# Latent attention's exact scores: one float32 product replaced by three rounded products, on one core

### Which function is being tuned?

```python
def _attend_blocks(q, k, v):          # q 1x512x16x96, k 1x768x16x96, v 1x768x16x64
    B, S, H, Dq = q.shape
    nb = S // Q_BLOCK
    qb = q.reshape(B, nb, Q_BLOCK, H, Dq).transpose(1, 0, 2, 3, 4)
    scale = QK_HEAD_DIM ** -0.5
    def one(qblk):
        s = jnp.einsum('bqhd,bkhd->bhqk', qblk, k, preferred_element_type=jnp.float32) * scale
        p = jax.nn.softmax(s, axis=-1).astype(v.dtype)
        return jnp.einsum('bhqk,bkhv->bqhv', p, v)
    o = lax.map(one, qb)
    return o.transpose(1, 0, 2, 3, 4).reshape(B, S, H * V_HEAD_DIM)
```

### What does the change do?

Each block of exact scores becomes three float32r products that add up in the same bank: the keys' rest (keys minus rounded keys) by the rounded queries, the rounded keys by the queries' rest, and the rounded keys by the rounded queries, which now carry the row of maxima and the row of ones (97 rows). The product of the two rests is left out. GpSimd makes the keys' rest of the next head ahead of a head's sums; VectorE makes the queries' rest behind a head's first maximum. The wait for the row of maxima moves behind the first two products of a head. The rounded copies have three slots where they had two, the staged ones two where they had four, and the sums of exponentials move into memory that this frees. The diff, whole:

```diff
--- before.py
+++ after.py
@@ -2970,7 +2970,8 @@
 
     QB = T // P
     ROW = QK
-    SLOTS = 4
+    SLOTS = 2
+    HIGHS = 3
     TILES = HEADS // 2
     HALF = BLOCKS // 2
     RING_EXPS = 2 * BLOCKS
@@ -2978,13 +2979,14 @@
     IN_SPARE = flat.shape[1] // T
     with ExitStack() as ctx:
         sb = lambda name, shape: core.sb("attend_" + name, shape, ctx)
-        qs = spare_q.rearrange("p a t -> p (a t)").rearrange("p (s t) -> p s t", s=SLOTS)[0:QK + 1]
-        ks = sb("k", [QK + 1, SLOTS, BOTH])
+        qs = spare_q.rearrange("p a t -> p (a t)")[0:QK, 0:SLOTS * T].rearrange("p (s t) -> p s t", s=SLOTS)
+        ks = sb("k", [QK, SLOTS, BOTH])
         more_exps = sb("exps", [P, RING_EXPS - IN_SPARE, T])
-        q_rounded, k_rounded = [core.sb("attend_rounded_" + name, [QK, 2, n], ctx, F32R) for name, n in (("q", T), ("k", BOTH))]
+        q_rounded, k_rounded = [core.sb("attend_rounded_" + name, [QK + 1, HIGHS, n], ctx, F32R) for name, n in (("q", T), ("k", BOTH))]
+        q_rest, k_rest = [core.sb("attend_rest_" + name, [QK, 2, n], ctx, F32R) for name, n in (("q", T), ("k", BOTH))]
         neg = sb("neg_max", [P, QB, QK + 1])
         stat = sb("maxima", [P, 2, 2])
-        total = sb("exp_totals", [P, 2, T])
+        total = spare_q.rearrange("p a t -> p (a t)")[:, SLOTS * T:(SLOTS + 2) * T].rearrange("p (e t) -> p e t", e=2)
         inverse = spare_sums.rearrange("p a t -> p (a t)")
         ps = core.ps
         WEIGHED, SUMS = ps[6], ps[7]
@@ -2994,11 +2996,11 @@
             n = (h * BLOCKS + x) % RING_EXPS
             return flat[:, n * T:(n + 1) * T] if n < IN_SPARE else more_exps[:, n - IN_SPARE, :]
 
-        names = ("staged0", "staged1", "staged2", "staged3", "prepared", "rounded", "score_sums", "maxed", "rows_turned", "row_ready", "t_sums", "exped",
+        names = ("staged0", "staged1", "prepared", "rounded", "q_rest_ready", "k_rest_ready", "score_sums", "maxed", "rows_turned", "row_ready", "t_sums", "exped",
                  "added", "weighed", "totalled", "inverted", "o_ready", "dve_order")
-        with core.stage("mla_attend", *names) as (block, staged0, staged1, staged2, staged3, prepared, rounded, score_sums, maxed, rows_turned, row_ready,
+        with core.stage("mla_attend", *names) as (block, staged0, staged1, prepared, rounded, q_rest_ready, k_rest_ready, score_sums, maxed, rows_turned, row_ready,
                                                   t_sums, exped, added, weighed, totalled, inverted, o_ready, dve_order):
-            staged = (staged0, staged1, staged2, staged3)
+            staged = (staged0, staged1)
 
             def blocks_weighed(n):
 
@@ -3013,14 +3015,25 @@
                 for n in range(HEADS):
                     s, two, four = n % SLOTS, n % 2, n % 4
                     if n >= SLOTS:
-                        sp.wait_ge(t_sums, (n - SLOTS + 1) * BLOCKS)
+                        sp.wait_ge(q_rest_ready, n - SLOTS + 1)
+                        sp.wait_ge(k_rest_ready, n - SLOTS + 1)
                     for dst, plain, turned in ((qs, qn, qr), (ks, kn, kr)):
                         sp.dma_start(dst[0:NOPE, s, :], plain[NOPE * two:NOPE * two + NOPE, n // 2, :]).then_inc(staged[s], 16)
                         sp.dma_start(dst[NOPE:QK, s, :], turned[ROPE * four:ROPE * four + ROPE, n // 4, :]).then_inc(staged[s], 16)
 
             @block.gpsimd
             def _(pool):
+                def rest(n):
+                    pool.wait_ge(rounded, n + 1)
+                    if n >= 2:
+                        pool.wait_ge(t_sums, (n - 1) * BLOCKS)
+                    pool.tensor_tensor(k_rest[:, n % 2, :], ks[:, n % SLOTS, :], k_rounded[0:QK, n % HIGHS, :], ALU.subtract) \
+                        .then_inc(k_rest_ready, 1)
+
+                rest(0)
                 for n in range(HEADS):
+                    if n + 1 < HEADS:
+                        rest(n + 1)
                     for x in range(1, BLOCKS):
                         pool.wait_ge(exped, n * BLOCKS + x + 1)
                         if x == 1 and n >= 2:
@@ -3042,8 +3055,8 @@
                     if n or x >= 2:
                         pe.wait_ge(maxed, n * QB + x - 1)
                     for part, (lo, width) in enumerate(KEY_BANKS):
-                        last = pe.matmul(ps[2 * (x % 2) + part][:, 0:width], q_rounded[:, n % 2, x * P:(x + 1) * P],
-                                         k_rounded[:, n % 2, lo:lo + width], start=True, stop=True)
+                        last = pe.matmul(ps[2 * (x % 2) + part][:, 0:width], q_rounded[0:QK, n % HIGHS, x * P:(x + 1) * P],
+                                         k_rounded[0:QK, n % HIGHS, lo:lo + width], start=True, stop=True)
                     last.then_inc(score_sums, 1)
 
                 def turn_rows(n):
@@ -3054,11 +3067,16 @@
 
                 def exact(n, x):
                     if x == 0:
-                        pe.wait_ge(row_ready, n + 1)
+                        pe.wait_ge(k_rest_ready, n + 1)
+                        pe.wait_ge(q_rest_ready, n + 1)
                     if n or x >= 2:
                         pe.wait_ge(exped, n * BLOCKS + x - 1)
-                    s = n % SLOTS
-                    pe.matmul(ps[4 + x % 2][:, :], ks[:, s, x * P:(x + 1) * P], qs[:, s, :], start=True, stop=True).then_inc(t_sums, 1)
+                    h, r, at, bank = n % HIGHS, n % 2, slice(x * P, (x + 1) * P), ps[4 + x % 2][:, :]
+                    pe.matmul(bank, k_rest[:, r, at], q_rounded[0:QK, h, :], start=True, stop=False)
+                    pe.matmul(bank, k_rounded[0:QK, h, at], q_rest[:, r, :], start=False, stop=False)
+                    if x == 0:
+                        pe.wait_ge(row_ready, n + 1)
+                    pe.matmul(bank, k_rounded[:, h, at], q_rounded[:, h, :], start=False, stop=True).then_inc(t_sums, 1)
 
                 def weigh(p, x):
                     pe.wait_ge(exped, (2 * p + 1) * BLOCKS + x + 1)
@@ -3098,13 +3116,13 @@
                 def round_head(n, dst, src):
                     s = n % SLOTS
                     act.wait_ge(staged[s], (n // SLOTS + 1) * 64)
-                    if n >= 2:
-                        act.wait_ge(score_sums, (n - 1) * QB)
-                    return act.activation(dst[:, n % 2, :], src[0:QK, s, :], ACT.Copy)
+                    if n >= HIGHS:
+                        act.wait_ge(t_sums, (n - HIGHS + 1) * BLOCKS)
+                    return act.activation(dst[0:QK, n % HIGHS, :], src[:, s, :], ACT.Copy)
 
                 def row(n):
                     act.wait_ge(rows_turned, n + 1)
-                    act.activation(qs[ROW:ROW + 1, n % SLOTS, :], ps[0][ROW:ROW + 1, :], ACT.Copy).then_inc(row_ready, 1)
+                    act.activation(q_rounded[ROW:ROW + 1, n % HIGHS, :], ps[0][ROW:ROW + 1, :], ACT.Copy).then_inc(row_ready, 1)
 
                 def exponential(n, x):
                     act.wait_ge(t_sums, n * BLOCKS + x + 1)
@@ -3130,7 +3148,7 @@
             @block.vector
             def _(dve):
                 o = Order(dve, dve_order)
-                dve.memset(ks[ROW:ROW + 1, :, :], 1.0)
+                dve.memset(k_rounded[ROW:ROW + 1, :, :].bitcast(F32), 1.0)
                 dve.memset(neg[:, :, :], 0.0).then_inc(prepared, 1)
                 dve.wait_ge(prepared, 1)
 
@@ -3151,6 +3169,11 @@
                         o.wait()
                         dve.tensor_scalar(neg[:, x, ROW:ROW + 1], stat[:, x % 2, 0:1], stat[:, x % 2, 1:2], -1.0, ALU.max, ALU.mult) \
                            .then_inc(maxed, 1)
+                        if x == 0:
+                            if n >= 2:
+                                dve.wait_ge(t_sums, (n - 1) * BLOCKS)
+                            dve.tensor_tensor(q_rest[:, n % 2, :], qs[:, n % SLOTS, :], q_rounded[0:QK, n % HIGHS, :], ALU.subtract) \
+                               .then_inc(q_rest_ready, 1)
                     if n >= 3 and n % 2:
                         divide((n - 3) // 2)
                 divide(TILES - 1)
```

### What did one profiled run look like?

The page is one execution under the profiler, slowest core; times in us unless marked ns, Lnnn a source line. Parts: engine busy times, 40 slices in busy tenths (PEclk is TensorE's granted clock), DMA queues, the critical chain, the costliest instruction groups (busy, mean ns, idle before and its releaser), DMA issues. The chain is left out here.

```text
span 3406.2 us, 55466 instructions
## 1 busy us (share of the span) xinstructions
PE 3156.1 (93%) x21670; PEld 2507.6 (74%) x21670; DVE 1629.8 (48%) x2395; ACT 1041.5 (31%) x1585; POOL 1089.0 (32%) x519
## 2 busy tenths in 40 slices
PE   7987788999999989999989899999999989899998
PEld 6855676787878767878668688888887333489987
DVE  6834543421131435311377656555555555467731
ACT  4422332212231623222231332222233334343322
POOL 3432112444434124444122022222232025534433
PEclk9978998999999989999699999999999879999999
DMA  4225334232223012222211111121111111122222
GB/s 137 92 90 173 120 127 155 86 99 86 99 89 116 32 57 88 93 88 96 99 46 53 55 56 62 63 66 62 55 62 50 42 47 41 31 87 87 93 85 86
DMA packets 79900, 277.03 MB, mean 81 GB/s; under 512 B 9388, under 2 KB 12268, under 8 KB 78859
## 3 DMA queue, kind: packets, MB, share of 16 engines
q1 hardware_dynamic: 79179, 274.35, 24.6%
q10 hardware_dynamic: 576, 0.62, 0.1%
HBM read 264.95 MB, written 2.12 MB: 78 GB/s over the span
## 5 line engine op out<-in xcount | busy, mean ns | idle before, releaser
L207 POOL TENSOR_TENSOR weights_low<-weight_ring,weights_high 128x1024 fp32r<-128x1024 f32 x359 | 888.9, 2476 | 1650.9 <-ACT weights_high L201 1650.9
L201 ACT ACTIVATE weights_high<-weight_ring 128x1024 fp32r<-128x1024 f32 x372 | 392.2, 1054 | 853.7 <-PE bank L266 843.4
L264 PE MATMUL bank<-ffn_in_high,weights_low 128*128 128x258 f32 (+2 forms) x1408 | 438.4, 311 | 10.6 <-DVE ffn_in_low L470 6.6
L266 PE MATMUL bank<-ffn_in_high,weights_high 128*128 128x258 f32 (+2 forms) x1408 | 437.7, 311 | 0.0
L265 PE MATMUL bank<-ffn_in_low,weights_high 128*128 128x258 f32 (+2 forms) x1408 | 437.4, 311 | 0.0
L264 PEld LDWEIGHTS bank<-ffn_in_high,weights_low 128*128 128x128 f32 x1408 | 266.7, 189 | 26.8 <-issue 7.1
L265 PEld LDWEIGHTS bank<-ffn_in_low,weights_high 128*128 128x128 f32 x1408 | 267.3, 190 | 14.8
L266 PEld LDWEIGHTS bank<-ffn_in_high,weights_high 128*128 128x128 f32 x1408 | 266.1, 189 | 14.2
L264 PE MATMUL bank<-mlp_down_high,weights_low 128*128 128x512 f32 x512 | 201.1, 393 | 8.0 <-DVE mlp_down_low L570 8.0
L264 PE MATMUL bank<-mlp_in_high,weights_low 128*128 128x512 f32 x512 | 202.5, 395 | 6.2 <-DVE mlp_in_low L470 6.2
L265 PE MATMUL bank<-mlp_in_low,weights_high 128*128 128x512 f32 x512 | 200.9, 392 | 0.0
(11 more groups left out here) (563 smaller groups left out, 6372.9 us busy)
## 6 DMA issues: line engine op xcount, KB each, us to landing
weight_ring<-in_mod SPq DMA_DIRECT2D x96, 512.0 KB, 4.4
weight_ring<-in_ffn_up SPq DMA_DIRECT2D x88, 512.0 KB, 3.5
weight_ring<-in_mlp_up SPq DMA_DIRECT2D x64, 512.0 KB, 3.4
weight_ring<-in_mlp_down SPq DMA_DIRECT2D x64, 512.0 KB, 3.4
weight_ring<-in_ffn_down SPq DMA_DIRECT2D x44, 512.0 KB, 3.4
weight_ring<-in_gdn_in SPq DMA_DIRECT2D x32, 512.0 KB, 3.4
weight_ring<-in_dswa_in SPq DMA_DIRECT2D x27, 512.0 KB, 3.5
weight_ring<-in_fh_in SPq DMA_DIRECT2D x16, 512.0 KB, 3.5
```

What stands on the lines that cost most here:

```text
L201: act.activation(self.high[:, (g.s0 + at) % SPLIT, 0:g.floats], raw, ACT.Copy).then_inc(self.high_ready, 1)
L207: pool.tensor_tensor(self.low[:, slot, 0:g.floats], self.ring[:, (g.c0 + at) % RING, 0:g.floats], self.high[:, slot, 0:g.floats], ALU.subt ...
L264: pe.matmul(bank, wl, ah, start=start, stop=False)
L266: return pe.matmul(bank, wh, ah, start=False, stop=stop)
```

### What were the times without the change?

| what | value |
|---|---|
| median of three executions | 3413.66 us (3413.15 to 3414.55) |
| the profiled execution's own time | 3408.02 us |
| its span in the profile | 3406.2 us |
| mean granted TensorE clock over the span | 0.951 |
| first and last product of rough scores | 2760.8 and 2936.7 us |
| first and last product of exact scores | 2769.5 and 2949.0 us |
| PE busy, stretch 2795 to 2845 us | 49.10 of 50.00 us |
| DVE, ACT, POOL busy in that stretch | 28.57, 22.30, 25.75 us |

### What was expected?

TensorE was taken to bound the stage, busy 21.55 of 22 us; 15 us saved less 4 at head ends less 1 in the first head gave about 10 us, so 3403 us, with 8 chances in 10 for 3396 to 3412 us.

### Did it help?

About level: a run takes 0.33% less time than it did.

The kernel takes 3397.93 us after the change and 3409.27 us before (medians of nine executions each, taken together); the ratio is 0.9967, 95% interval 0.9958 to 0.9977, so it is faster by 0.33%, 11 us. The profiled execution took 3398.91 us with a span of 3397.1 us.

The account below looks back on a forecast made before the run.

Parts of the forecast that it names:

- 0.86 us for a block before and 0.70 us after: TensorE, exact scores: two 0.43 us passes become three products 0.23 us apart, saving 0.16 us in each of 96 blocks.
- 4 of the 15 us lost at the ends of heads: Where heads meet, savings of a head's last block or two only lengthen TensorE's idle: 4 us lost over 16 heads.
- the idle of 0.40 us: Where a head begins, TensorE already idles 0.40 us for the row of maxima.
- 1.5 blocks a head: At each head's end, 1.5 blocks of 0.16 us bring no gain; in 16 heads 4 us.
- ScalarE alone: At a head's start, the row of maxima waits for ScalarE's rounding and exponentials, idling TensorE 0.40 us.
- 1 us in the first head: VectorE's queries' rest, 0.69 us a head, has room except in the first head, where maxima alone run: about 1 us.
- the strongest way to a slower kernel: VectorE's rest delays second-tile maxima, all 16 heads 0.69 us longer, about 3425 us; slower by over 0.2% had chance 0.11.
- GpSimd's subtraction of the keys' rest: On GpSimd, it falls a head ahead of its use and fits idle time, with no loss counted.
- 15 less 4 less 1: Whole stage: 15 us saved in blocks, 4 lost at head ends, 1 in the first head; about 10 us gained.
- the stated range: Whole kernel: 3396 to 3412 us around 3403 us, with 8 chances in 10.

### Why was the prediction right?

**The main cause.** A block of exact scores costs TensorE less as three float32r products than as one float32 product, in a stage that TensorE bounds. The float32 product is two matmul records of 0.43 us, 0.86 us together; the three products start 0.23 us apart, 0.70 us together. With the float32 product put back on the new kernel, and the rests, the rings and the freed memory kept, the kernel took 1.000 times the time of before (0.999 to 1.001), and the stage 202.5 us, against 191.5 us with the change and 202.5 us before. Only the moved wait for the row of maxima went back with it, and that can matter in the last head alone, since in every other head the rough scores ahead of the first exact block wait for the same row. So the three cheaper products are the cause of the gain of 11 us.

**What a product costs.** The prediction took 0.86 us for a block before and 0.70 us after, the latter from an earlier stage that does the same three products at the same granted clock of 1.00. Measured is 0.70 us. In the middle of a head, where nothing else interferes, the distance from one tile of rough scores to the next fell from 2.42 to 2.26 us: 0.155 us a block, as forecast, 15 us for 96. Two such tiles before, then two after:

```profile
2861.68 0.62 PE L3045 MATMUL bank<-attend_rounded_k,attend_rounded_q 96*128 96x512 f32 x2
2864.10 0.62 PE L3045 MATMUL bank<-attend_rounded_k,attend_rounded_q 96*128 96x512 f32 x2
```

```profile
2870.30 0.62 PE L3058 MATMUL bank<-attend_rounded_k,attend_rounded_q 96*128 96x512 f32 x2
2872.56 0.62 PE L3058 MATMUL bank<-attend_rounded_k,attend_rounded_q 96*128 96x512 f32 x2
```

It mattered to look at the clock beside the spacing: in another stretch of the trace before (1219 to 1232 us), at a granted clock of 0.50, a float32r product of 512 columns starts 0.43 us after another. Whoever sets three times that number against the 0.86 us of a float32 product at the full clock forecasts a loss of 0.43 us a block, 41 us in all. The stage itself shows what both forms take at a granted clock of 0.50, in its first exact blocks; the first two lines are before (the clock is that of 2769.0 to 2774.2 us), the others after (2772 to 2776 us):

```profile
2769.49 1.91 PE L3061 MATMUL bank<-ctx,attend_k 97*128 97x512 f32 x2
2771.83 1.91 PE L3061 MATMUL bank<-ctx,attend_k 97*128 97x512 f32 x2
...
2772.11 0.63 PE L3075 MATMUL bank<-attend_rounded_q,attend_rest_k 96*128 96x512 f32 x1
2774.03 0.63 PE L3075 MATMUL bank<-attend_rounded_q,attend_rest_k 96*128 96x512 f32 x1
```

With one tile of rough scores between them, two exact blocks start 2.34 us apart before and 1.92 us after: at this clock the three products save about 0.42 us a block, more than the 0.155 us at the full clock. The Trainium skill, FP8 and Floating Point Precision, section TensorE Precision Notes, says that true FP32 takes four passes through the array. The trace comes near that in the time, 0.86 us being 3.7 times the 0.23 us of a float32r product, but it shows two records a product, each of 0.43 us.

**What is given back.** The prediction had 4 of the 15 us lost at the ends of heads, 0.16 us for 1.5 blocks in each. Measured is a period of two heads of 21.60 us, not 23.01: 1.41 us gained of 1.86 (12 blocks of 0.155 us), so 0.45 us are lost, about 3.6 us in eight pairs. The size was right. They are all behind the fourth tile of rough scores, in the part that holds a head's last three blocks: 4.57 us where it was 4.89 (0.14 of the 0.46 us lost) in one head, and 3.88 where it was 4.04 (0.31 of the 0.46 lost) in the other. The first three blocks of each head give all that they save. The last block of a head, behind the turning of the maxima, gives nothing in either head of a pair: from that turning to the next head's rough scores it takes 1.86 us before and 1.89 us after in one head, 1.51 us before and after in the other. So a wait stands there in both heads, though the idle of 0.40 us, which the prediction put at the start of every head, is marked in every second head alone. The rest, 0.12 us a pair, is lost ahead of the turning: in one of the two heads the two blocks there bring it forward by 0.19 us, from 2.18 to 1.99 us behind the fourth tile, and not by 0.31. That makes the saving of about one block lost in one head and of two in the other. The prediction's 1.5 blocks a head, which it had from no row, are right as their mean; that the mean fits is partly luck. The fourth tile, the turning and the next rough scores of both heads, before:

```profile
2867.37 0.62 PE L3045 MATMUL bank<-attend_rounded_k,attend_rounded_q 96*128 96x512 f32 x2
2869.55 0.60 PE L3052 MATMUL bank<-ident,attend_neg_max 128*97 128x128 f32 x4
2871.41 0.59 PE L3045 MATMUL bank<-attend_rounded_k,attend_rounded_q 96*128 96x512 f32 x2 [0.40 <-issue]
...
2877.41 0.62 PE L3045 MATMUL bank<-attend_rounded_k,attend_rounded_q 96*128 96x512 f32 x2
2880.79 0.60 PE L3052 MATMUL bank<-ident,attend_neg_max 128*97 128x128 f32 x4
2882.30 0.59 PE L3045 MATMUL bank<-attend_rounded_k,attend_rounded_q 96*128 96x512 f32 x2
```

The same after:

```profile
2863.14 0.62 PE L3058 MATMUL bank<-attend_rounded_k,attend_rounded_q 96*128 96x512 f32 x2
2865.13 0.68 PE L3065 MATMUL bank<-ident,attend_neg_max 128*97 128x128 f32 x4
2867.02 0.59 PE L3058 MATMUL bank<-attend_rounded_k,attend_rounded_q 96*128 96x512 f32 x2 [0.52 <-issue]
...
2872.56 0.62 PE L3058 MATMUL bank<-attend_rounded_k,attend_rounded_q 96*128 96x512 f32 x2
2875.62 0.60 PE L3065 MATMUL bank<-ident,attend_neg_max 128*97 128x128 f32 x4
2877.13 0.60 PE L3058 MATMUL bank<-attend_rounded_k,attend_rounded_q 96*128 96x512 f32 x2 [0.20 <-issue]
```

**What that loss is.** The prediction named ScalarE alone, which makes the row of maxima behind the rounding and the exponentials. That is too narrow. With the row put ahead of the fifth exponential TensorE's idle before the next head went away, and the period became 21.73 us, no shorter: the wait moved to the exact scores, which need the fifth exponential's bank, and to VectorE, whose reciprocal of 3.35 us and division of 0.69 us hold back the first maximum of the next head. With the keys rounded earlier and the row, the reciprocal and the division cut to one column in both kernels the difference between them rose from 1.41 to 1.69 us (22.11 against 20.42 us); which of these parts it needs was not tried. What still lacks is mostly the wait for VectorE's fourth maximum, about 0.1 us a pair; some 0.06 us stay unexplained.

**The rests on VectorE and GpSimd.** The prediction gave the queries' rest no cost except 1 us in the first head, and named as the strongest way to a slower kernel that it holds up the maxima in all heads. With it cut to one column from the third head on the period stayed at 21.60 us and the stage at 191.5 us, to 0.1 us. In the first head it does hold them up: the fourth tile of rough scores starts 10.09 us behind the stage's start, where it was 9.51 us, so 0.58 us and not 1. But in the run with the float32 product put back, which makes the whole rest, that tile is as late (10.11 us) and the fourth tile of the second head is not (20.11 us, and 20.09 us before); its stage took 202.5 us, as before. So the term of 1 us was too much: the delay is 0.6 us where it arises and nothing in the stage of that run; no run cuts the first head's rest with the three products in place. GpSimd's subtraction of the keys' rest, which the prediction fitted into idle time, cost nothing there either.

**The sum.** 15 less 4 less 1 gave 10 us, and 3413.66 less 10 is 3403 us. The stage became 11.0 us shorter: 14.9 us less the 3.6 of the ends of heads is 11.3 us, and where the last 0.3 us went was not traced. The measured median lies lower still, at 3397.93 us, for the larger part because the nine executions of before had a median of 3409.27 us, where the first three of them, known to the prediction, had 3413.66. The difference was forecast by its mechanism; that the time itself stayed in the stated range, 2 us from its lower end, owes something to the width of that range.

### What carries over to other kernels?

Where TensorE bounds, a float32 product can be worth taking apart into rounded parts and rests even at three products for one, if other engines have room for the rests; here it was at both levels of the granted clock. Price it from the spacing of starts at the same granted clock, not from durations or from another clock. Then ask where in the period the saving can arrive: here every block in the middle of a head paid in full, and the three blocks ahead of the hand-over from head to head paid about half. When an idle at such a hand-over is to be removed, look for the second and third wait behind it first, since an edit that removes only the longest can gain nothing.

### What did the runs show of the hardware that was not expected?

VectorE's subtraction of the queries' rest took 0.68 us at least, 0.74 us in the median and 1.32 us at most, though it always has 96 x 512 elements; GpSimd's of the keys' rest took 1.82 us in the first head and 2.2 to 2.3 us from the second on. VectorE in the kernel after:

```profile
2782.51 1.31 DVE L3175 TENSOR_TENSOR attend_rest_q<-ctx,attend_rounded_q 96x512 fp32r<-96x512 f32 x1
...
2857.43 1.02 DVE L3175 TENSOR_TENSOR attend_rest_q<-ctx,attend_rounded_q 96x512 fp32r<-96x512 f32 x1
```

GpSimd beside them; L3044 adds up exponentials, L3030 makes the keys' rest:

```profile
2781.99 1.28 POOL L3044 TENSOR_TENSOR ctx<-ctx,mla_latents 128x512 f32<-128x512 f32 x1
...
2856.63 1.26 POOL L3044 TENSOR_TENSOR ctx<-ctx,attend_exps 128x512 f32<-128x512 f32 x1
2857.86 2.28 POOL L3030 TENSOR_TENSOR attend_rest_k<-attend_k,attend_rounded_k 96x768 fp32r<-96x768 f32 x1
```

The Trainium skill, GPSIMD Engine Reference, section 1. Specifications, says that GpSimd shares its interfaces to SBUF with VectorE and contends with VectorE's instructions that have two SBUF inputs. Both subtractions are of that kind, and the trace agrees. It also says which overlap goes with the longer time: the one with a GpSimd instruction that is already under way. With 0.19 us of an addition left when VectorE's subtraction starts it takes 0.73 to 0.74 us, with 0.47 to 0.49 us left 1.02 to 1.04 us, with 0.77 us left 1.32 us. With GpSimd idle (the second head), and with GpSimd's subtraction starting 0.11 us behind it (the first head), it takes 0.68 us. In the kernel with the row of maxima put ahead of the fifth exponential, every second of VectorE's subtractions starts 0.13 us ahead of one of GpSimd's additions and takes 0.68 us; that addition takes 1.68 us, where its neighbours take 1.27 to 1.29. GpSimd's subtraction likewise takes 1.82 us with no subtraction of VectorE beside it, and 2.2 to 2.3 us when it starts while one is running. Here none of it shows in the stage's time: with VectorE's subtraction cut to one column from the third head on it stayed at 191.5 us.
